# Layer 1's output projection: the gate folded into the weights, x added in one VectorE step

## What was changed

The output weights of layer 1 are loaded as fp32 by SyncE, half after half, into a staging area (`WST`) in the arena that the output buffers use later. GpSimd multiplies each half by the gate, broadcast over the eight row chunks, and writes bf16 into the same places of `W0` and `W1`; one such multiply has 8 x 512 elements in each of 128 partitions. x is loaded by SyncE into eight output buffers instead of six, and VectorE adds the projection to it in one step out of PSUM. The accumulating transfers and the separate additions of tiles 12 to 15 are gone. The square of a tile comes one tile after it instead of two, its scaling two tiles after it instead of four, and the last five tiles rotate over three pairs of PSUM banks.

```diff
@@ -195,8 +195,8 @@
     s_bar = sem("phase_ends")
     o_dve = Own(sem("dve_own"))
     d_w0, d_w1 = sem("w0_landed"), sem("w1_landed")
-    W0_LOADS = ['conv_gate', 'conv', 'z0', 'na_v', 'out1']
-    W1_LOADS = ['q0', 'four', 'out1']
+    W0_LOADS = ['conv_gate', 'conv', 'z0', 'na_v']
+    W1_LOADS = ['q0', 'four']
     w0_at = {n: 16 * (i + 1) for i, n in enumerate(W0_LOADS)}
     w1_at = {n: 16 * (i + 1) for i, n in enumerate(W1_LOADS)}
 
@@ -1602,13 +1602,12 @@
     d_fg = sem("fg_landed")
     po_pe, po_t, po_sq, po_ms, po_rs, po_y = (sem("out_projected"), sem("out_gated"), sem("out_squares"), sem("out_meansq"),
                                               sem("out_rstd"), sem("out_scaled"))
-    d_ac, ac_at = d_pl + [sem("pool_slot4_landed"), sem("pool_slot5_landed")], [16, 16, 16, 16, 0, 0]
-    d_ot, ot_at = d_st + [sem("store4"), sem("store5")], [64, 64, 64, 64, 0, 0]
-    XN = [AR.alloc([D], F32) for _ in range(4)] + XT
+    d_ob, ob_at = d_st + [sem(f"out_buffer{i}_moved") for i in range(4, 8)], [64] * 4 + [0] * 4
+    XN = [AR.alloc([D], F32) for _ in range(4)] + XT + [KNs[0][:, 0:2 * D].bitcast(F32), QBs[0][:, 0:2 * D].bitcast(F32)]
+    WST = ARt[:, (AR.off - 4 * 4 * D) // 2:AR.off // 2].bitcast(F32).rearrange("p (k n) -> p k n", k=KC)
     FG = EBGs[0].rearrange("p h a q -> p (h a q)")[:, 0:2 * D].bitcast(F32)
-    TAIL, BYDVE = 10, 12
-    XR = [KNs[0][:, 0:2 * D].bitcast(F32), QBs[0][:, 0:2 * D].bitcast(F32)]
-    po_xn = sem("out_residual_added")
+    TAIL = 10
+    w_sc = sem("out_weights_gated")
 
     def out_tile(n):
 
@@ -1617,56 +1616,61 @@
         return t if t is not None and t < TAIL else None
 
     def out_bank(t, half):
-        return {13: 0, 14: 2}.get(t, 6) + half
+        return (6 if t <= TAIL else [0, 2, 6][(t - TAIL - 1) % 3]) + half
+
+    def out_weights(sp, part):
+        sp.dma_start(out=WST, in_=w_out_d[1].rearrange("(k q) n -> q k n", q=128)[:, :, 512 * part:512 * (part + 1)]).then_inc(d_fg, 16)
 
     def sp_out1(sp):
+        out_weights(sp, 1)
+        sp.wait_ge(w_sc, 1)
+        out_weights(sp, 0)
         sp.wait_ge(ne_m, biased[3 * PER_HG - 1])
         sp.wait_ge(ns_pe, 3 * PER_HG)
+
+        def xload(t):
+            if t >= 8:
+                sp.wait_ge(d_ob[t % 8], ob_at[t % 8] + 32 * (t // 8))
+            sp.dma_start(out=XN[t % 8], in_=xsrc(1, t)).then_inc(d_ob[t % 8], 16)
+
+        sp.wait_ge(w_sc, 2)
         sp.dma_start(out=FG, in_=fg_d.partition_broadcast(128)).then_inc(d_fg, 16)
-
-        def xload(t):
-            if t >= BYDVE + 2:
-                sp.wait_ge(po_xn, 2 * (t - BYDVE - 1))
-            sp.dma_start(out=XR[t % 2], in_=xsrc(1, t)).then_inc(d_x[t % 2], 16)
-
-        xload(BYDVE)
-        xload(BYDVE + 1)
+        for t in range(8):
+            xload(t)
         for t in range(NTL):
-            if t in (8, 10):
-                xload(10 + t // 2)
             sp.wait_ge(po_y, t + 1)
-            sp.dma_start(out=out_d[t * 128:(t + 1) * 128, :], in_=XN[t % 6]).then_inc(d_ot[t % 6], 16)
-        for i in range(6):
-            sp.wait_ge(d_ot[i], ot_at[i] + 16 * len(range(i, NTL, 6)))
+            sp.dma_start(out=out_d[t * 128:(t + 1) * 128, :], in_=XN[t % 8]).then_inc(d_ob[t % 8], 16)
+            if 2 <= t < 10:
+                xload(t + 6)
+        for i in range(8):
+            sp.wait_ge(d_ob[i], ob_at[i] + 64)
+
+    def pool_weights(pool, part):
+        if part == 1:
+            pool.wait_ge(d_g1, 16)
+        pool.wait_ge(d_fg, 32 - 16 * part)
+        to = W0[:, :, 512:1024] if part == 1 else W1[:, :, 0:512]
+        pool.tensor_tensor(to, WST, GATE[:, 0, 512 * part:512 * (part + 1)].unsqueeze(1).broadcast_to([128, KC, 512]), op=ALU.mult).then_inc(w_sc, 1)
 
     def pool_out1(pool):
-        def rstd(t):
+        for t in range(NTL):
             pool.wait_ge(po_sq, t + 1)
             pool.tensor_scalar(MSQ[:, t:t + 1], SS[:, t:t + 1], 1.0 / D, EPS, op0=ALU.mult, op1=ALU.add).then_inc(po_ms, 1)
             pool.wait_ge(po_ms, t + 1)
             pool.tensor_tensor(RS[:, t:t + 1], MSQ[:, t:t + 1], NHB[:, 0:1], op=ALU.pow).then_inc(po_rs, 1)
 
-        for t in range(NTL):
-            if t < BYDVE:
-                pool.wait_ge(po_t, 2 * (t + 1))
-                pool.dma_start(out=XN[t % 6], in_=xsrc(1, t), accum_op=ALU.add).then_inc(d_ac[t % 6], 16)
-            if t > 1:
-                rstd(t - 2)
-        rstd(NTL - 2)
-        rstd(NTL - 1)
-
     def pe_project1(pe, t):
         if t == 0:
-            pe.wait_ge(d_w0, w0_at['out1'])
-            pe.wait_ge(d_w1, w1_at['out1'])
+            pe.wait_ge(w_sc, 2)
         if t % 4 == 0:
             pe.wait_ge(no_n, 13 + t // 4)
-            if t < BYDVE:
+            if t < TAIL:
                 pe.wait_ge(nz_d, 14 + t // 4)
         for half in range(2):
-            prev = 12 if t == 15 else t - 1
-            if 0 < t < 13 or t == 15:
-                pe.wait_ge(po_t, 2 * prev + half + 1)
+            if 0 < t <= TAIL:
+                pe.wait_ge(po_t, 2 * (t - 1) + half + 1)
+            elif t >= TAIL + 3:
+                pe.wait_ge(po_t, 2 * (t - 3) + half + 1)
             for k in range(KC):
                 m = pe.matmul(bank(out_bank(t, half)), YT[:, k, t * 128:(t + 1) * 128], W1[:, k, 0:512] if half == 0 else W0[:, k, 512:1024],
                               start=(k == 0), stop=(k == KC - 1))
@@ -1674,33 +1678,24 @@
 
     def dve_out1(dve, t):
 
-        if t == 0:
-            dve.wait_ge(d_g1, 16)
-        if t >= 6:
-            dve.wait_ge(d_ot[t % 6], ot_at[t % 6] + 16 * (t // 6))
         for half in range(2):
             sl = slice(half * 512, (half + 1) * 512)
             dve.wait_ge(po_pe, 2 * t + half + 1)
-            dve.tensor_tensor(XN[t % 6][:, sl], bank(out_bank(t, half)), GATE[:, 0, sl], op=ALU.mult).then_inc(po_t, 1)
-            if t >= BYDVE:
-                dve.wait_ge(po_t, 2 * t + half + 1)
-                dve.wait_ge(d_x[t % 2], xt_count[t % 2] + 16 * ((t - BYDVE) // 2 + 1))
-                dve.tensor_tensor(XN[t % 6][:, sl], XN[t % 6][:, sl], XR[t % 2][:, sl], op=ALU.add).then_inc(po_xn, 1)
+            if half == 0:
+                dve.wait_ge(d_ob[t % 8], ob_at[t % 8] + 32 * (t // 8) + 16)
+            dve.tensor_tensor(XN[t % 8][:, sl], bank(out_bank(t, half)), XN[t % 8][:, sl], op=ALU.add).then_inc(po_t, 1)
 
     def dve_scale1(dve, t):
         dve.wait_ge(po_rs, t + 1)
         if t == 0:
-            dve.wait_ge(d_fg, 16)
-        dve.scalar_tensor_tensor(XN[t % 6], XN[t % 6], RS[:, t:t + 1], FG, op0=ALU.mult, op1=ALU.mult).then_inc(po_y, 1)
+            dve.wait_ge(d_fg, 48)
+        dve.scalar_tensor_tensor(XN[t % 8], XN[t % 8], RS[:, t:t + 1], FG, op0=ALU.mult, op1=ALU.mult).then_inc(po_y, 1)
 
     def act_square1(act, t):
-        if t < BYDVE:
-            act.wait_ge(d_ac[t % 6], ac_at[t % 6] + 16 * (t // 6 + 1))
-        else:
-            act.wait_ge(po_xn, 2 * (t - BYDVE + 1))
+        act.wait_ge(po_t, 2 * t + 2)
         if t > 0:
             act.wait_ge(po_sq, t)
-        act.activation(NJUNK[:], XN[t % 6], AF.Square, accum_out=SS[:, t:t + 1]).then_inc(po_sq, 1)
+        act.activation(NJUNK[:], XN[t % 8], AF.Square, accum_out=SS[:, t:t + 1]).then_inc(po_sq, 1)
 
     def nth_of(f):
         return len([1 for g in FILLS[:f] if g[0] == FILLS[f][0]]) + 1
@@ -1731,10 +1726,10 @@
         na_weights(pool, 2)
         bias(2)
         last_gate(1)
-        wload(pool, W0, d_w0, w_out_d[1], 512, 512, 512)
+        pool_weights(pool, 1)
         bias(3)
         last_gate(2)
-        wload(pool, W1, d_w1, w_out_d[1], 0, 512)
+        pool_weights(pool, 0)
 
     def pe_na(pe):
         pe.wait_ge(d_w0, w0_at['na_v'])
@@ -1873,12 +1868,12 @@
                 gate_exp(u)
             if hg < 3 and G == 2 and p == 2:
                 bias_exp(hg + 1)
-            if out_tile(n) is not None and out_tile(n) >= 2:
-                act_square1(act, out_tile(n) - 2)
+            if out_tile(n) is not None and out_tile(n) >= 1:
+                act_square1(act, out_tile(n) - 1)
         from_unit(15)
         log(15)
         recip(15)
-        for t in range(TAIL - 2, NTL):
+        for t in range(TAIL - 1, NTL):
             act_square1(act, t)
 
     def dve_na(dve):
@@ -1939,19 +1934,13 @@
                 finish(u - 1)
             if out_tile(n) is not None:
                 dve_out1(dve, out_tile(n))
-                if out_tile(n) >= 4:
-                    dve_scale1(dve, out_tile(n) - 4)
+                if out_tile(n) >= 2:
+                    dve_scale1(dve, out_tile(n) - 2)
         times_sum(15)
         finish(15)
         for t in range(TAIL, NTL):
             dve_out1(dve, t)
-            if t < BYDVE:
-                dve_scale1(dve, t - 4)
-            elif t < BYDVE + 2:
-                dve_scale1(dve, 2 * t - 16)
-                dve_scale1(dve, 2 * t - 15)
-            else:
-                dve_scale1(dve, t - 2)
+            dve_scale1(dve, t - 2)
         for t in range(NTL - 2, NTL):
```

## What the kernel has to compute

```python
# layer 1 (layer_cd); w_out is 1024 x 1024, x is 2048 x 1024 for each batch element
shift, scale, gate = adaln(c[:, None, :], w_ada, b_ada)
...
y_d = neighborhood_attn(q, k, v, ck, cv, rpb)
y = jnp.concatenate([y_c, y_d], axis=-1) * jax.nn.silu(z)
x = x + gate * (y @ w_out)
...
return rms_norm(x, final_norm_g)      # x / sqrt(mean(x*x) + EPS) * g
```

## Where the time went without the edit

| what | us |
|---|---|
| median of 3 runs (1080.89 to 1087.07) | 1085.75 |
| the profiled execution | 1084.59 |
| its span on the slowest core, core 0 | 1083.0 |
| its span on the other cores | 1064.8 to 1079.9 |
| TensorE, ScalarE, VectorE, GpSimd busy | 949.9, 708.4, 588.8, 102.0 |
| output weights, second and first half: transfer issued at | 909.81, 958.54 |
| first output tile starts on TensorE | 983.48 |

### Its profile

One profiled execution on the slowest core, in us unless ns is written; L12 is line 12 of the kernel. 1 busy time (PEld: TensorE's weight loads), 2 busy tenths in 40 slices (PEclk: granted clock), 3 DMA queues, 4 the chain that ended last, 5 costly groups with the idle time before them and its releaser, 6 DMA issues.

```text
span 1083.0 us, 20246 instructions; the slowest of 8 cores (1064.8 to 1083.0 us)
## 1 busy us (share of the span) xinstructions
PE 949.9 (88%) x6754; PEld 392.1 (36%) x6821; DVE 588.8 (54%) x1011; ACT 708.4 (65%) x950; POOL 102.0 (9%) x169
## 2 busy tenths in 40 slices
PE   4878888789899998999999997889898999999883
PEld 1333444433233332332444453334343333333331
DVE  3467787654424334433667774453423655564667
ACT  3156764579799998999867884412124868785532
POOL 6021010000000000000011011000100000001322
PEclk9899999989899998999999998999999999999997
DMA  9994662682121120601234447230630133043676
GB/s 178 163 219 66 133 98 40 88 142 60 40 49 45 39 54 1 125 8 40 79 117 125 148 137 137 98 30 1 88 30 1 11 50 55 15 99 57 133 168 227
DMA packets 59890, 91.86 MB, mean 85 GB/s; under 512 B 17639, under 2 KB 41703, under 8 KB 59661
## 3 DMA queue, kind: packets, MB, share of 16 engines
q0 software_dynamic: 41456, 38.47, 25.4%
q1 hardware_dynamic: 18334, 52.09, 15.4%
HBM read 96.18 MB, written 16.81 MB: 104 GB/s over the span
## 4 chain that ended last, share of the span: by engine, by line
PE 61%; ACT 12%; DMA 9%; DVE 8%; issue 8%; another core or an unknown queue 1%; ACTq 0%; POOL 0%; DVEq 0%; POOLq 0%; SPq 0%
PE PS L1771 8%; PE PS L874 6%; DMA YT<-w_ada 6%; ACT ARENA L947 5%; PE PS L889 5%; PE PS L1111 4%; PE PS L1128 3%; PE PS L901 3%; PE PS L1671 3%; PE PS L1748 3%; PE PS L1783 3%; PE PS L1429 3%; PE PS L1803 2%; PE PS L918 2%; PE PS L1180 2%
## 5 line engine op out<-in xcount | busy, mean ns | idle before, releaser
L947 ACT ACTIVATE ARENA<-PS 128x1024 bf16<-128x1024 f32 x292 | 274.1, 1050 | 13.3 <-PE PS L874 11.8
L874 PE MATMUL PS<-ARENA 64*128 64x512 bf16 x576 | 115.5, 393 | 11.7 <-ACT ARENA L947 7.9
L1771 PE MATMUL PS<-HT,W 128*128 128x512 bf16 (+1 forms) x398 | 92.0, 376 | 3.9 <-issue 2.5
L889 PE MATMUL PS<-ARENA 128*64 128x512 bf16 x584 | 93.8, 402 | 0.2 <-ACT ARENA L947 0.2
L1865 ACT ACTIVATE ARENA<-PS 128x1024 bf16<-128x1024 f32 (+1 forms) x68 | 65.3, 984 | 35.5 <-PE PS L1783 35.4
L874 PEld LDWEIGHTS PS<-ARENA 64*128 64x128 bf16 x576 | 31.9, 93 | 121.3 <-issue 121.3
L984 DVE TENSOR_SCALAR YT<-PS,VT 128x512 bf16<-128x512 f32 (+1 forms) x20 | 13.9, 696 | 101.4 <-PE PS L918 101.4
L1111 PE MATMUL PS<-HT,W 128*128 128x512 bf16 (+1 forms) x318 | 64.9, 358 | 0.1
L1128 PE MATMUL PS<-ARENA,YT 128*128 128x512 bf16 x278 | 63.8, 379 | 0.7 <-issue 0.2
L1671 PE MATMUL PS<-W,YT 128*128 128x512 bf16 x249 | 56.7, 379 | 8.4 <-DVE YT L1919 4.7
L901 PE MATMUL PS<-ARENA 128*32 128x256 bf16 x1168 | 59.6, 282 | 0.8 <-DVE ARENA L975 0.8
(11 more groups left out here) (237 smaller groups left out, 1645.1 us busy)
## 6 DMA issues: line engine op xcount, KB each, us to landing
YT<-w_ada POOLq DMA_DIRECT2D x12, 1024.0 KB, 13.9
XTB<-x SPq DMA_DIRECT2D x16, 512.0 KB, 5.4
xs<-ARENA SPq DMA_DIRECT2D x16, 512.0 KB, 3.1
out<-ARENA SPq DMA_DIRECT2D x12, 512.0 KB, 5.8
ARENA<-ARENA SPq DMA_DIRECT2D x64, 82.7 KB, 2.1
ARENA<-x SPq DMA_DIRECT2D x10, 512.0 KB, 4.6
ARENA<-ARENA SPq DMA_DIRECT2D x64, 65.8 KB, 2.0
W<-w_in POOLq DMA_DIRECT2D x4, 1024.0 KB, 14.9
```

What stands on the lines that cost most here:

```text
L874: m = pe.matmul(to, k, QT[64 * h:64 * (h + 1), p, b * 512:(b + 1) * 512], start=True, stop=True)
L889: pe.matmul(bank(4 + u % 2)[64 * h:64 * (h + 1), :], VA0[:, kt, 128 * h:128 * h + 64], PTs[n % NPT][:, h, :], start=first, stop=last)
L947: act.activation(PTs[n % NPT], PSt[n % 2][:, :].rearrange("p (a n) -> p a n", a=2), AF.Exp, scale=0.125).then_inc(at_e, 1)
L1771: m = pe.matmul(bank(6 + f % 2)[:, 0:tn], Wn[:, k, w0:w0 + 128], HT[:, k, t0:t0 + tn], start=(k == 0), stop=(k == KC - 1))
```

## Measured

New time over old: 1.0064, so slower.

The changed kernel takes 1091.54 us in the median of 20 runs, against 1085.03 us for the kernel before, also 20 runs. The ratio is 1.0064, with a 95% interval of 1.0048 to 1.0080: it is slower by 0.6%, some 7 us. In runs in which the clock of a whole die was held down (up to 1179.58 us) the time says nothing of the kernel, and the ratio leaves them out.

A forecast was written before the change was run, and what follows sets the result against it. TensorE was taken to bound the stage before the output projection, hand-offs the last stage. With 13 us gained and 9 to 10 us lost to lockout, 1082 us was forecast (near 1073 us without lockout), range 1071 to 1089 us.

The forecast's parts named there:

- bound by hand-offs: Last stage: transfers adding x and VectorE's second step in tiles 12 to 15 set the time; removing them gains 13 us.
- 2 us of waits: Before tile 10 in the last stage: some 2 us of waiting would go too, an estimate within the 13 us gained.
- might stand still: Near 910 and 958 us: a shared-port lock halts VectorE's two-SBUF-operand multiplies while GpSimd reads; somewhat likelier than not.
- the lower end: Both GpSimd multiplies: of 8 to 16 us lost in all on TensorE, 9 to 10 us was taken.
- the worst case: Both GpSimd multiplies last over 11 us and the stopped TensorE also loses clock: 1093 us; slower 0.10.
- stop after about a step: Before the output projection: TensorE, taking VectorE's product 0.6 us after it is done, stops, losing 4 to 8 us each time.
- the upper price of 16 us: Both GpSimd multiplies: 8 us of TensorE time lost each time, the top of 8 to 16 us in all.

## Afterwards

### Why the prediction was wrong

The main cause of the measured outcome: GpSimd's two multiplies of the weights by the gate, 9.2 us each, kept VectorE's multiply of the exponentials by the bias, whose operands both lie in SBUF, waiting until they ended (7.80 us instead of 0.69 us), and with it the copy that TensorE needs for its next scores, which VectorE makes a few steps later. TensorE, which was busy 29.2 of 30 us in this part of the kernel, stood for 7.1 us each time and then worked at 1.2 GHz for 3 to 5 us. That lost 17.1 us in the profiled run, more than the 12.6 us that the new last stage gained. With the weights loaded by a casting transfer, without the multiplies and the gate, and all else of the change kept, the kernel took 1073.8 us, against 1085.1 us for the kernel before; with the multiplies alone added to the kernel before, it took 15.6 us more than that kernel.

Step by step:

- The last stage was said to be bound by hand-offs (the accumulating transfers, the second VectorE step), and the change to make TensorE its bound, worth 13 us. The mechanism was right: TensorE ran the last six tiles without a stop, and the gain was 12.6 us in the traces and 11.3 us by the medians of the kernel without the multiplies. That the size fits so well is partly luck. 2 us of waits were to go ahead of tile 10, and only 0.5 us went, as ScalarE's waits for x there had cost TensorE almost nothing. The part from tile 10 to the end was to shrink by some 11 us and shrank by 12.2 us: the six tiles took 20.9 us and not 21.8 us, and 7.5 us and not 7.9 us followed the last addition.
- GpSimd's multiply was put at 6 to 11 us. It took 9.2 us. The Trainium skill (GPSIMD Engine Reference, "3.1 Elementwise — side-by-side cycle accounting") gives some 2.6 cycles at 1.2 GHz for an element of such an instruction, which for 4096 elements makes 8.9 us, an estimate; the trace agrees.
- It was said that VectorE's multiplies might stand still while GpSimd reads, held for only somewhat likelier than not. They did: 7.80 us instead of 0.69 us, until 0.5 us after GpSimd's end. Beside 10.8 us of GpSimd fills that only write, VectorE's multiplies took 0.69 us, and its copy out of PSUM took 0.68 us beside GpSimd's multiply. This fits what the Trainium skill states (SBUF — State Buffer, "Who interferes with whom"): VectorE and GpSimd share one pair of ports under an exclusive lock, and a VectorE instruction with two SBUF inputs contends with a GpSimd instruction that reads SBUF, not with one that only writes it.
- The step that failed is the price of it. The prediction allowed 4 to 8 us each time and then took the lower end, 9 to 10 us in all. Measured were 9.0 and 8.1 us on the profiled core, 16.3 to 17.2 us in all over the eight cores. There was no reason for the lower end. VectorE's multiply came 1.9 us behind GpSimd's start and waited for the other 7.3 us, and VectorE had only 0.39 us to spare ahead of the copy that TensorE already waited for, so 6.8 us reached TensorE. The lower clock behind the gap cost another 2.2 us the first time and 1.2 us the second; this term was mentioned only for the worst case and stood at nothing in the sum. The full price, 17 us by the time from the first GpSimd multiply to the first output tile (90.8 us, against 73.7 us before), would have given 1085.75 - 13 + 17 = 1090 us, an estimate, where 1091.5 us were measured.
- The path to TensorE was also read wrongly. TensorE was to stop after about a step, as it takes the product of such a multiply 0.6 us after it is done. The pair of products 0.6 us behind that multiply reads another buffer; the pair that reads its result came 4.7 us behind it. TensorE ran on for 4.5 us after VectorE was held, and then stopped for VectorE's copy.
- The range ended at 1089 us, about what the upper price of 16 us gives without any loss of clock, so it missed the measured time, and "faster" with 0.44 and "within 0.5%" with 0.46 left only 0.10 for what came.

### What to carry to other kernels

Before elementwise work is given to an idle GpSimd, look at what VectorE does at that moment. In these runs a VectorE instruction with both tensor operands in SBUF waited until the GpSimd instruction that read SBUF had ended. VectorE had only 0.4 us to spare ahead of what TensorE needed next, so an instruction of 9.2 us cost some 8 to 9 us each time. Cutting it into small instructions does not free the pipeline when VectorE has several such instructions in a row, as each waits for one part: eight parts brought the loss from 9.0 and 8.1 us down to 6.6 us each time only. GpSimd work that only wrote did not delay VectorE, and neither did GpSimd's reading while VectorE copied out of PSUM.

### What the runs showed that was not expected

Cut into eight parts of 512 elements, the multiply took 12.06 us instead of 9.18 us, and VectorE and GpSimd took turns for as long as both had work that reads SBUF: each of the six VectorE instructions with two SBUF operands took 1.16 to 1.61 us, and each GpSimd part 1.27 to 1.72 us. TensorE came back at 0.61 us for a pair of score products behind a gap of 5.34 us as well as behind one of 7.12 us (granted clock 0.50 both times), so the shorter gap did not keep the clock up. Fills by GpSimd of 4096 fp32 elements took 3.51 us each and delayed nothing: the distance between two landmarks of the pipeline was 48.73 us with them and without them.
